# Rotary part of the attention scores: two float32 products replaced by two fp32r products with high and low halves

### What is the reference?

```python
q = (_rmsnorm(c_q, q_norm) @ w_qb).reshape(b, s, MLA_HEADS, MLA_QK)
q_nope, q_rope = q[..., :QK_NOPE], q[..., QK_NOPE:]
kv = (_rmsnorm(c_kv, kv_norm) @ w_kvb).reshape(b, s, MLA_HEADS, QK_NOPE + V_HEAD)
k_nope, v = kv[..., :QK_NOPE], kv[..., QK_NOPE:]
q_rope = _rope(q_rope, cos[:, :, None, :], sin[:, :, None, :])
k_rope = _rope(k_rope, cos, sin)
q = jnp.concatenate([q_nope, q_rope], axis=-1)
k = jnp.concatenate([k_nope, broadcast(k_rope)], axis=-1)
# in blocks of 128 queries, masked by chunks of 64 keys:
sc = jnp.einsum('bqhd,bkhd->bhqk', qb, k).astype(jnp.float32) * scale
p = jax.nn.softmax(jnp.where(mask, sc, -jnp.inf), axis=-1)
```

### What does the change do?

The rotary products of a head become fp32r. The 64 rotary rows of the query are split into a high half (rows 0 to 63) and a low half (rows 64 to 127) of one stationary tile QR, one for each head; the rotated key stands twice, in rows 0 to 63 and 64 to 127, once as its high half (KRH) and once as its low half (KRL). Two fp32r products against KRH and KRL replace the one float32 product. The order within a head changes too: the rotary products of the first block come first. ScalarE gets two full copies (QRH) and eight 32-row copies for each group, in two new steps "rope high" and "rope more", and VectorE's "rope rest" has eight 32-row subtractions in place of four 32-row operations, behind a wait for ScalarE. QR has two sets of buffers instead of four, so the copies of group n wait for the scores of group n-2. For the key one copy on ScalarE and one subtraction on VectorE are new, and two fills fall away.

```diff
-            for what in ("rope", "rope rest"):
+            for what in ("rope", "rope high", "rope more", "rope rest"):
                 next(qn)
                 yield
                 say(what, g)
...
-                    a = [blk(QKN, 2 * h), (qrA, qrB)[i % 2][g]]
-                    k = [blk(QKN, 2 * h + 1), KR[i // 2]]
-                    for j in range(2):
-                        mm(S[:, 0:128], a[j][:, 0:128], k[j][:, 0:128], j == 0, False)
-                    mm(S[:, 0:128], uv[:, 0:128], uv[:, 128:256], False, True)
-                    for j in range(2):
-                        mm(S[:, 128:384], a[j][:, 128:256], k[j], j == 0, False)
-                    mm(S[:, 256:384], uv[:, 0:128], uv[:, 128:256], False, True).then_inc(s_msc, 1)
+                    q, k, r = blk(QKN, 2 * h), blk(QKN, 2 * h + 1), QR[g % 2][i]
+                    mm(S[:, 0:128], r[:, 0:128], KRH[:, 0:128], True, False)
+                    mm(S[:, 0:128], r[:, 0:128], KRL[:, 0:128], False, False)
+                    mm(S[:, 0:128], uv[:, 0:128], uv[:, 128:256], False, False)
+                    mm(S[:, 0:128], q[:, 0:128], k[:, 0:128], False, True)
+                    mm(S[:, 128:384], q[:, 128:256], k, True, False)
+                    mm(S[:, 256:384], uv[:, 0:128], uv[:, 128:256], False, False)
+                    mm(S[:, 128:384], r[:, 128:256], KRH[:, :], False, False)
+                    mm(S[:, 128:384], r[:, 128:256], KRL[:, :], False, True).then_inc(s_msc, 1)
...
+                elif what in ("rope high", "rope more"):
+                    ac.wait_ge(s_rot, n + 1)
+                    if what == "rope high":
+                        for m in range(2):
+                            ac.activation(QRH[m][:, :], qr[n % 2][m], ACT.Copy)
+                        if n >= 2:
+                            ac.wait_ge(s_msc, 4 * n - 4)
+                    for i in ((0, 1) if what == "rope high" else (2, 3)):
+                        for m in range(2):
+                            ins = ac.activation(QR[n % 2][i][32 * m:32 * m + 32, :], qr[n % 2][m][32 * i:32 * i + 32, :],
+                                                ACT.Copy)
+                        ins.then_inc(s_roth, 1)
...
                 elif what == "rope rest":
-                    for o in (0, 64):
-                        q1, q2 = slice(o, o + 32), slice(o + 32, o + 64)
-                        tt(A[q2, :], x2[q1, :], rt[1][q1, :], ALU.add)
-                        ins = tt(B[q1, :], x1[q2, :], rt[0][q2, :], ALU.subtract)
-                    ins.then_inc(s_rope, 1)
-                    dv.wait_ge(s_rope, n + 1)
+                    dv.wait_ge(s_roth, 4 * n + 4)
+                    for i in range(4):
+                        o = slice(32 * i, 32 * i + 32)
+                        for m in range(2):
+                            to = QR[n % 2][i][64 + 32 * m:96 + 32 * m, :]
+                            tt(to, qr[n % 2][m][o, :], QRH[m][o, :].bitcast(F32), ALU.subtract).then_inc(s_rope, 1)
```

More of the change, by code:

```diff
@@ L479, in plan @@
     go(zp, 4)
+    say("krope high")
+    go(zp, 1)
     say("krope fill")
@@ L944, in build @@
         qr = [[ar(12288 + 512 * j + 256 * m, 256) for m in range(2)] for j in range(2)]
-        qrA, qrB = [[ar(13312 + 512 * g + 256 * j, 256) for g in range(4)] for j in range(2)]
-        KR = [ar(15360, 256), ar(20992, 256)]
+        QR = [[ar_r(f"QR{j}{i}", 13312 + 1024 * j + 256 * i, 256) for i in range(4)] for j in range(2)]
+        KRF, KRH, KRL = ar(18432, 256), ar_r("KRH", 15360, 256), ar_r("KRL", 20992, 256)
+        QRH = [ar_r(f"QRH{m}", 18944 + 256 * m, 256) for m in range(2)]
         uv = sb("uv", 256, BF, at=a0_ + 4 * 15616)
@@ L1119, in build @@
         s_nsc, s_nhi, s_nlo = sem("s_nsc"), sem("s_nhi"), sem("s_nlo")
+        s_rot, s_roth = sem("s_rot"), sem("s_roth")
         s_krr, s_kr12, s_krm, s_zt, s_rope = sem("s_krr"), sem("s_kr12"), sem("s_krm"), sem("s_zt"), sem("s_rope")
@@ L1362, in pe_program @@
                     if i == 0:
-                        pe.wait_ge(s_krm, 1)
-                        pe.wait_ge(s_rope, g + 1)
+                        pe.wait_ge(s_krm, 3)
+                        pe.wait_ge(s_rope, 8 * g + 8)
                         pe.wait_ge(*outed(f"qn{g}", 3))
                         pe.wait_ge(*outed(f"kn{g}", 3))
-                    a = [blk(QKN, 2 * h), (qrA, qrB)[i % 2][g]]
-                    k = [blk(QKN, 2 * h + 1), KR[i // 2]]
-                    for j in range(2):
-                        mm(S[:, 0:128], a[j][:, 0:128], k[j][:, 0:128], j == 0, False)
-                    mm(S[:, 0:128], uv[:, 0:128], uv[:, 128:256], False, True)
-                    for j in range(2):
-                        mm(S[:, 128:384], a[j][:, 128:256], k[j], j == 0, False)
-                    mm(S[:, 256:384], uv[:, 0:128], uv[:, 128:256], False, True).then_inc(s_msc, 1)
+                    q, k, r = blk(QKN, 2 * h), blk(QKN, 2 * h + 1), QR[g % 2][i]
[7 more added lines that the diff above has]
+                    mm(S[:, 128:384], r[:, 128:256], KRL[:, :], False, True).then_inc(s_msc, 1)
                     free[3 + h % 2] = s_mex, h + 1
@@ L1731, in act_program @@
                     high_scaled(4 * n, (CP, KP)[n], (cq, ckv)[n])
+                elif what == "krope high":
+                    ac.wait_ge(s_krm, 1)
+                    ac.activation(KRH[:, :], KRF, ACT.Copy).then_inc(s_krm, 1)
                 elif what == "silu table":
@@ L1744, in act_program @@
                     if what[:2] == "qr" and g >= 2:
-                        ac.wait_ge(s_rope, g - 1)
+                        ac.wait_ge(s_rope, 8 * g - 8)
                     to = qr[g % 2][n] if what[:2] == "qr" else blk(QKN, 2 * (4 * g + n))
@@ L1751, in act_program @@
                     if g == 0 and n == 0:
-                        ac.wait_ge(s_krm, 1)
+                        ac.wait_ge(s_krm, 3)
                         ac.wait_ge(s_zt, 12)
@@ L2270, in dve_program @@
                     chain(tt(rt[1], kr2, sin, ALU.mult))
[L2271 to L2274, removed]
+                    chain(tt(KRF, rt[0], rt[1], ALU.subtract))
                 elif what == "krope sin":
@@ L2277, in dve_program @@
                     chain(tt(rt[1], kr2, cos, ALU.mult))
-                    for o, k in zip((32, 96), KR):
-                        tt(k[o:o + 32, :], rt[0][o:o + 32, :], rt[1][o:o + 32, :], ALU.add)
+                    for o in (32, 96):
+                        ins = tt(KRF[o:o + 32, :], rt[0][o:o + 32, :], rt[1][o:o + 32, :], ALU.add)
+                    ins.then_inc(s_krm, 1)
                 elif what == "krope fill":
-                    for half, k in enumerate(KR):
-                        dv.memset(k[64 - 64 * half:128 - 64 * half, :], 0.0)
+                    dv.wait_ge(s_krm, 2)
+                    tt(KRL[:, :], KRF, KRH[:, :].bitcast(F32), ALU.subtract)
                     dv.tensor_copy(uv[:, 0:128], C("u"))
@@ L2294, in dve_program @@
                     x1, x2 = qr[n % 2]
-                    A, B = qrA[n], qrB[n]
                     dv.wait_ge(*outed(f"qr{n}", 1))
@@ L2300, in dve_program @@
                     chain(tt(x2, x2, cos, ALU.mult))
-                    tt(A, x1, rt[0], ALU.subtract)
-                    chain(tt(B, x2, rt[1], ALU.add))
+                    tt(x1, x1, rt[0], ALU.subtract)
+                    tt(x2, x2, rt[1], ALU.add).then_inc(s_rot, 1)
                 elif what == "rope rest":
-                    x1, x2 = qr[n % 2]
-                    A, B = qrA[n], qrB[n]
-                    for o in (0, 64):
-                        q1, q2 = slice(o, o + 32), slice(o + 32, o + 64)
-                        tt(A[q2, :], x2[q1, :], rt[1][q1, :], ALU.add)
-                        ins = tt(B[q1, :], x1[q2, :], rt[0][q2, :], ALU.subtract)
-                    ins.then_inc(s_rope, 1)
-                    dv.wait_ge(s_rope, n + 1)
+                    dv.wait_ge(s_roth, 4 * n + 4)
[4 more added lines that the diff above has]
+                            tt(to, qr[n % 2][m][o, :], QRH[m][o, :].bitcast(F32), ALU.subtract).then_inc(s_rope, 1)
                 elif what[:2] == "kn" and what[3:] == " out":
```

### What does the profiler show before the change?

The page is one execution under the profiler, slowest core; times in us unless marked ns, Lnnn a source line. Parts: engine busy times, 40 slices in busy tenths (PEclk is TensorE's granted clock), DMA queues, the critical chain, the costliest instruction groups (busy, mean ns, idle before and its releaser), DMA issues.

```text
span 1938.1 us, 25274 instructions
## 1 busy us (share of the span) xinstructions
PE 1932.4 (100%) x9878; PEld 1642.0 (85%) x9878; DVE 1379.1 (71%) x2059; ACT 996.6 (51%) x1421; POOL 0.2 (0%) x4
## 2 busy tenths in 40 slices
PE   9999999999999999999999999999999999999999
PEld 7889988988888888898888888888888888888887
DVE  6877778986555687998788887489666444666654
ACT  5545555675556545585566655444444333444442
POOL 0000000000000000000000000000000000000000
PEclk9999999999999999999999999999999999999999
DMA  8454325555544455545534345555555555555563
GB/s 328 172 193 179 131 96 187 177 198 190 193 163 151 176 194 196 196 174 198 217 122 152 113 158 197 199 185 190 185 190 207 199 202 190 192 184 195 186 227 109
DMA packets 51706, 353.20 MB, mean 182 GB/s; under 512 B 5652, under 2 KB 7196, under 8 KB 9860
## 3 DMA queue, kind: packets, MB, share of 16 engines
q1 hardware_dynamic: 50016, 348.84, 50.2%
q10 hardware_dynamic: 1572, 2.75, 0.4%
HBM read 349.47 MB, written 2.11 MB: 181 GB/s over the span
## 4 chain that ended last, share of the span: by engine, by line
PE 93%; DVE 5%; ACT 1%; issue 1%; ACTq 0%; DVEq 0%
PE bank L1236 93%; DVE WL L2171 2%; DVE AR L2361 0%; ACT WH L1663 0%; DVE ft L2954 0%; DVE AR L2474 0%; DVE XP L2357 0%; DVE AR L2471 0%; DVE XP L2459 0%; PE bank L1381 0%; DVE AR L2350 0%; DVE AR L2385 0%; DVE AR L2384 0%; ACT XP L1800 0%; ACT L1676 0%
## 5 line engine op out<-in xcount | busy, mean ns | idle before, releaser
L1663 ACT ACTIVATE WH<-raw 128x1024 fp32r<-128x1024 f32 x649 | 683.7, 1057 | 679.8 <-PE bank L1236 672.1
L2171 DVE TENSOR_TENSOR WL<-raw,WH 128x1024 fp32r<-128x1024 f32 x649 | 783.9, 1222 | 300.9 <-ACT WH L1663 296.9
L1236 PE MATMUL bank<-WH,FP 128*128 128x512 f32 x1408 | 434.5, 389 | 0.1
L1236 PE MATMUL bank<-XP,WH 128*128 128x512 f32 (+2 forms) x1328 | 418.3, 388 | 0.4 <-DVE XP L2459 0.2
L1236 PE MATMUL bank<-WH,XP 128*128 128x512 f32 (+1 forms) x1216 | 379.0, 389 | 0.2 <-DVE WL L2171 0.2
L1236 PEld LDWEIGHTS bank<-WH,FP 128*128 128x128 f32 x1408 | 264.4, 188 | 55.8 <-DVE WL L2171 1.0
L1236 PEld LDWEIGHTS bank<-XP,WL 128*128 128x128 f32 (+1 forms) x1248 | 234.0, 187 | 48.0 <-issue 0.7
L1236 PE MATMUL bank<-WL,FP 128*128 128x512 f32 x704 | 274.0, 389 | 0.0
L1236 PEld LDWEIGHTS bank<-WH,XP 128*128 128x128 f32 x1216 | 226.7, 188 | 44.8 <-DVE WL L2171 0.5
L1236 PE MATMUL bank<-XP,WL 128*128 128x256 f32 (+2 forms) x1248 | 258.3, 279 | 0.1
L1236 PE MATMUL bank<-WL,XP 128*128 128x512 f32 (+1 forms) x608 | 233.5, 384 | 0.0
(11 more groups left out here) (339 smaller groups left out, 1647.4 us busy)
## 6 DMA issues: line engine op xcount, KB each, us to landing
raw<-in_W SPq DMA_DIRECT2D x326, 1024.0 KB, 4.8
out<-XT ACTq DMA_DIRECT2D x8, 256.0 KB, 2.4
raw<-in_W SPq DMA_DIRECT2D x3, 512.0 KB, 6.9
X<-in_x SPq DMA_DIRECT2D x3, 512.0 KB, 12.6
AR<-rv SPq DMA_DIRECT2D x1, 1024.0 KB, 5.9
cst<-in_cst SPq DMA_DIRECT2D x1, 899.5 KB, 11.8
raw<-in_W SPq DMA_DIRECT2D x2, 256.0 KB, 4.4
AR<-in_sgu SPq DMA_DIRECT2D x1, 512.0 KB, 5.9
```

The source lines that it names most:

```text
L1236: return pe.matmul(o, lhsT, rhs, start=start, stop=stop)
L1663: ac.activation(w_slot(WH, s), raw_half(hf), ACT.Copy).then_inc(s_hi, 1)
L2171: tt(w_slot(WL, s), raw_half(pl.half_of[s]), w_slot(WH, s).bitcast(F32), ALU.subtract).then_inc(s_lo, 1)
```

### How fast was the old version?

| what | value |
|---|---|
| median of 3 runs | 1939.32 us (1939.25 to 1939.57) |
| the profiled execution's own time | 1939.51 us |
| its span in the profile | 1938.1 us |
| PE busy | 1932.4 us, 100% of the span |
| PE weight loads (PEld) busy | 1642.0 us, 85% |
| DVE busy | 1379.1 us, 71% |
| ACT busy | 996.6 us, 51% |
| granted TensorE clock | 9 or more tenths in all 40 slices |
| chain that ended last | PE 93%, DVE 5%, ACT 1%, issue 1% |

### What was predicted before the run?

The prediction took TensorE to bound the stretch; 3.9 us gained by the products minus 1.6 us of stalls made 2.3 us less, 1937.0 us, with a range of 1934.0 to 1941.5 us.

### Faster or slower?

The kernel needs nearly the same time, 0.37% more.

With the change the kernel takes 1946.65 us (median of 5 runs, 1945.81 to 1947.01) against 1939.57 us before: a ratio of 1.0037, 95% interval 1.0027 to 1.0048. The profiled execution took 1946.65 us, with a span of 1945.2 us.

What follows compares the result with a forecast made beforehand.

Steps and rivals of the forecast that it cites:

- TensorE bounds the stretch: Attention scores: TensorE is busy throughout, with 93% of the wait chain; other engines' work counts only where TensorE waits.
- The gain of the products: Rotary score products on TensorE: fp32r for float32 saves 0.18 to 0.30 us a head, 2.9 to 4.8 us over 16.
- The stalls: TensorE held by late kn results, with only three banks turning over: 0 to 1 us a group, 1.6 us for four.
- The price of the added work: Each group: ten ScalarE copies of some 0.38 us, 3.8 us; four more VectorE operations of 0.42 us, 1.7 us.
- The strongest way to the other side: Scores: 128-column fp32r costs as much as float32, plus 1 us stall a group, 1943 us; slower by over 0.2%: 0.15.

### Why was the prediction wrong?

A time of 1937.0 us was forecast, 2.3 us less than before; the kernel got 7.1 us slower. The main cause of the 7.1 us is this: the new steps on ScalarE and VectorE stand ahead of the copies that empty the banks of qn and kn in lists that run in order, and each list waits for the other, so TensorE stood still some 7.9 us in the attention, against 0.2 us before. Restarts and a fall of the clock add some 3 us to that (an estimate, worked out below). The cheaper products give back only 3.5 us. Run alone, the new products took 1935.73 us and the new steps 1949.05 us, against 1939.26 us before; with the same steps placed behind the key projection the kernel took 1938.47 us.

**That TensorE bounds the stretch** and work elsewhere counts only where TensorE waits: right. ScalarE is busy 15.2 us longer and VectorE 4.9 us, and TensorE waited only where a bank was emptied late.

**The gain of the products, 2.9 to 4.8 us with 3.9 in the sum**: right, with some luck in its parts. Alone they gained 3.5 us. No fp32r product of 128 columns stood in the trace before; the estimate of 0.12 to 0.24 us for two of them met 0.18 us in nine heads and fell short of 0.26 to 0.28 us in seven. Two products of 256 columns were put at 0.24 us and take 0.32 us, since the first of them stands behind products of other types. Before the change the first projection products behind the head paid the same 0.08 us (0.32 us from 207.58 to 207.90, and 0.24 us from 176.11 to 176.35 after it), so this error cancels.

**The stalls, 0 to 1 us a group and 1.6 us for four groups**: this step failed. The mechanism was named rightly (each engine waits for the other, qn and kn results queue behind, three banks turn over), but its size was 9.8 us with the new steps alone, or 8.1 us in the one run of them without a fall of the clock: five to six times the term. The prediction took the 1.6 us without working out from rows how late a result would come. That alone turned the forecast gain into a loss. What the trace shows instead is a chain in which every link adds: in the first group ScalarE waited 0.58 us for the rotation and copied for 4.1 us in two steps, VectorE idled 3.40 us for it, subtracted for 3.56 us and split a weight block for 1.2 us before the first result of kn. That result was copied at 161.22 us instead of 156.91 us, 4.3 us late, and TensorE needed its bank again for the fourth block of kn, with only two blocks of 1.44 us in between. In the third group VectorE idled 2.41 us for the copies and TensorE did not wait: a head's scores and a value product stood between the blocks of kn, so the fourth came later. In the last group the chain also caught the attention behind it: VectorE idled 4.18 us for a copy of the gated product that stood behind ScalarE's QR copies, and TensorE later waited 1.48 us.

**The price of the added work**, ten copies of 0.38 us on ScalarE and four more operations of 0.42 us on VectorE for each group: right. Groups of ScalarE and VectorE after, 145 to 290 us (count, busy us, mean ns):

```profile
L1775 ACT ACTIVATE QR<-AR 32x256 fp32r<-32x256 f32 x32 | 13.2, 414 | 0.5
L1770 ACT ACTIVATE QRH<-AR 128x256 fp32r<-128x256 f32 x8 | 2.9, 412 | 2.5 <-DVE AR L2318 2.5
...
L2325 DVE TENSOR_TENSOR QR<-AR,QRH 32x256 fp32r<-32x256 f32 x32 | 13.4, 418 | 7.4 <-ACT QR L1775 6.5
L2318 DVE TENSOR_TENSOR AR<-AR 128x256 f32<-128x256 f32 x4 | 1.7, 417 | 0.0
```

A 32-row copy takes 414 ns and a 32-row subtraction 418 ns, as long as the same columns on 128 rows (412 and 417 ns). The Trainium skill's page "VectorE: DVE Perf Modes" (section "Why `tensor_reduce` can't reduce along partition axis") says that the engine streams along the free dimension with every partition a lane of its own; VectorE's two rows agree. So the added work was priced well, and the step failed on what stands behind that work in the lists.

**The strongest way to the other side**, an fp32r product of 128 columns as dear as the float32 one with 1 us of stall a group, 1943 us: the side was right and the cause was not. The 128-column pair costs 0.18 us in most heads where the float32 product cost 0.23, and the products alone made the kernel faster.

**What the sum left out**: restarts and the clock. From 156.21 to 157.85 us two products stood 1.64 us apart instead of the usual 0.12, of which the trace counts 1.37 us as idle, so a wait costs some 0.15 us more than it shows. The two products behind it took 0.34 us (157.85 to 158.19) instead of 0.24, another 0.1 us. Over eight waits that makes some 2 us, and the fall of the clock, told below, 1 to 1.6 us. With 7.7 us more of waits and 3.5 us of gain these estimates give 7.2 to 7.8 us, against 7.1 measured. They also say why TensorE's busy time fell by only 0.7 us (from 1932.4 to 1931.7 us): restarts and slow products count as busy.

One worry was no cause: that QR has two sets of buffers instead of four. In the waits of the trace after, no copy into QR waits for TensorE. No run tried four sets.

### What carries over to other kernels?

Where engines hand work to and fro, count the chain and not the sum of the work: a step that waits for another engine delays everything behind it in its own list, and a wait in both directions adds both delays. Put such steps behind the copies that empty the banks of the bounding engine, and at a point with room before their result is needed; here the place alone decided 7.9 us (1938.47 us with the steps behind the keys) while the cheaper products were worth 3.5. An operation on 32 rows took as long here as one on 128, so splitting a tile by heads multiplies the cost on the vector engines.

### What did the runs show of the hardware?

TensorE's clock fell once, after the stalls of the last group. Two-microsecond stretches of the trace with the change (us, PE busy with instructions, granted clock, DMA share, GB/s):

```profile
242.00:244.00 2.00, 0.84 (x7) 1.00 0.00 0
244.00:246.00 2.00, 1.07 (x9) 1.00 0.00 0
246.00:248.00 2.00, 1.09 (x5) 1.00 0.41 98
248.00:250.00 2.00, 2.00 (x7) 0.62 1.00 422
250.00:252.00 2.00, 2.00 (x6) 0.53 0.01 4
252.00:254.00 2.00, 2.00 (x10) 1.00 0.00 0
```

TensorE was busy for 3.0 of the 6 us from 242 to 248 us, and the grant then fell to about half, the lower of its two levels (1.2 of 2.4 GHz), for some 3.5 us. The nine products from 248.37 to 252.01 us took 3.64 us, where nine at the full clock take 2.0 (0.68 us for three, 252.70 to 253.38): about 1.6 us. The three runs of the change with a mean clock of 0.999 took 1946.65 to 1947.01 us and the two at 1.000 took 1945.81 and 1945.82 us, some 1 us less. With the new steps alone the runs differ by 1.7 to 2.1 us in the same way. So the fall costs 1 to 2 us where it comes. The kernel before has 1.000 in all 25 runs beside the experiments, and so have all runs of the products alone and of the two kernels with moved steps. The Trainium skill's page "TensorE: Matmul & The Clock Gate" (Part 1) states that TensorE's clock gate has these two levels and goes by how busy TensorE has been recently; the rows agree. Full DMA engines, the rival in these rows (422 GB/s from 248 to 250 us), don't do it by themselves: from 180 to 182 us they moved 426 GB/s at a clock of 1.00. So, as these rows read, idle time that other engines cause can cost TensorE a second time; no run tests the cause of the fall alone.

An fp32r product of 128 columns has no surcharge here that undoes its gain: two of them with different moving operands took about 0.06 and 0.12 us in nine heads, against 0.23 us for one float32 product. In the other seven, behind float32 transposes or a wait, the first of the two took 0.14 to 0.16 us, and the products alone still made the kernel 3.5 us faster.
